# Moving kept-value stores, mask rows and past-key/value loads between queues in an 8-core decoder step

## What was changed

GpSimd's list loses the load of past keys, the wait for the nine key stores and the load of past values. It loads the mask rows into a tile of their own, laid over `whi`, whose last reader is the last `("V", 0)` chunk, and it issues the nine stores of kept values as soon as the past values are in. ScalarE issues the load of past keys after chunk 37 and that of past values after the `SB` exponentials (c = 67), and waits for the key stores ahead of its first copy into `mask_sb`. TensorE spreads the masks two chunks later (parts 1 and 2) and one chunk later (part 3).

```diff
-MASKS_AT = {FIRST[("KA", 0)] + 1: (0,), T0 + 1: (1, 2), T0 + 4: (3,)}
+MASKS_AT = {FIRST[("KA", 0)] + 1: (0,), T0 + 3: (1, 2), T0 + 5: (3,)}
...
-        whi, wlo = sb("whi", [P, 2048], F32R), sb("wlo", [P, 2048], F32R)
+        (whi,), (mask_rows,) = overlay([("whi", [P, 2048], F32R)], [("mask_rows", [DT, SB_KEYS], F32)])
+        wlo = sb("wlo", [P, 2048], F32R)
...
             pool.wait_ge(chunk_done, LAST[("V", 0)] + 1)
-            pool.dma_start(kvc[:], a["kT_b"]).then_inc(kc_in, 16)
-            for k in range(4):
-                pool.wait_ge(keys_kept[k], 16 * len(range(k, NKEY, 4)))
-            pool.dma_start(mask_sb[0:DT], a["mask_sb"][0:DT]).then_inc(mask_in, 16)
+            pool.dma_start(mask_rows[:], a["mask_sb"][0:DT]).then_inc(mask_in, 16)
...
             pool.dma_start(o["v_new"], vnat[0:NO]).then_inc(v_stored, 16)
-            pool.wait_ge(scores, NU)
-            pool.dma_start(kvc[:], a["v_b"]).then_inc(vc_in, 16)
+            pool.wait_ge(vc_in, 16)
+            for b in range(NKEY):
+                skip, dst = keep_rows(b, slice(W, 2 * W))
+                pool.dma_start(dst, vc[skip:P, b]).then_inc(values_kept, 16)
...
-            def keep_values():
-                act.wait_ge(vc_in, 16)
-                for b in range(NKEY):
-                    skip, dst = keep_rows(b, slice(W, 2 * W))
-                    act.dma_start(dst, vc[skip:P, b]).then_inc(values_kept, 16)
-
...
                     at, lo, hi = MASK_SB[k - 1]
+                    if k == 1:
+                        for b in range(4):
+                            act.wait_ge(keys_kept[b], 16 * len(range(b, NKEY, 4)))
                     last = act.activation(mask_sb[0:64, lo:hi], bank[at][0:64, 0:hi - lo], ACT.Copy)
...
                     copy_keys(KEYS_AT[c - 1])
+                if c == LAST[("V", 0)] + 1:
+                    act.wait_ge(chunk_done, LAST[("V", 0)] + 1)
+                    act.dma_start(kvc[:], a["kT_b"]).then_inc(kc_in, 16)
                 if c in EXP_AT:
                     exps(EXP_AT[c])
+                    if EXP_AT[c] == NU - 1:
+                        act.wait_ge(scores, NU)
+                        act.dma_start(kvc[:], a["v_b"]).then_inc(vc_in, 16)
...
                 if c == ROWS_AT:
-                    keep_values()
                     act.wait_ge(values, NU)
...
-                    mm = spread(bank[at][0:64, 0:hi - lo], mask_sb[0:DT, lo:hi])
+                    mm = spread(bank[at][0:64, 0:hi - lo], mask_rows[:, lo:hi])
```

## The program it belongs to

```python
def project_inputs(x, pos, w_in):
    h = jnp.einsum('bsd,de->bse', x, w_in)
    qa, ka, va, qb, kb, vb, ga, gb = jnp.split(h, _col_splits(), axis=-1)
    ...  # q and k are rotated (rope)

def gathered_window_attn(q, kv_buf, dilation, sink=None):   # the new tokens
    Lb = kv_buf.shape[1] - T
    idx = Lb + np.arange(T)[:, None] - dilation * np.arange(B_KEYS)[None, :]
    g = jnp.take(kv_buf, np.clip(idx, 0, None).reshape(-1), axis=1)
    ...
    scores = jnp.where(valid[None, :, None, None, :], scores, NEG)
    p, lse = _softmax_stats(scores, sink_b)
    out = jnp.einsum('ntkgj,ntjkd->ntkgd', p.astype(vg.dtype), vg)

# in reference(): for each of three dilated groups, past rows and new rows are read,
# and the last rows of the buffer are returned as the new cache
for g, (win, dil) in enumerate(B_PATTERNS):
    buf = jnp.concatenate([b_caches[g][l], jnp.stack([kb[:, :, g], vb[:, :, g]], 2)], 1)
    o, lse = gathered_window_attn(qb[:, :, g, :, None, :], buf, dil)
    b_s[g].append(buf[:, buf.shape[1] - min(win, PAST_LEN + T):])
o_b = combine_dilations(outs, lses)
hs = finish_layer(hs, o_a, o_b, ga, gb, *rest)   # branches, gates, norm, MLP, norm
```

## The kernel as it stood

| | |
|---|---|
| time, median of three runs (lowest to highest) | 804.32 us (804.08 to 804.35) |
| profiled execution: its own time, span of the slowest core | 804.92 us, 803.1 us |
| spans of the eight cores | 796.7 to 803.1 us |
| TensorE busy | 613.2 us, 76% |
| VectorE, ScalarE, GpSimd busy | 114.1, 98.8, 19.8 us |
| moved by DMA | 261.05 MB, mean 325 GB/s |

### Profiler output for the unedited kernel

How to read it: one execution, slowest core, us unless ns; L and a number is a source line. 1 busy time by engine, 2 the same in 40 slices (tenths; PEclk the granted TensorE clock), 3 DMA queues, 4 the chain that set the end, 5 groups by cost and what they waited for, 6 DMA issues and landing times.

```text
span 803.1 us, 6835 instructions; the slowest of 8 cores (796.7 to 803.1 us)
## 1 busy us (share of the span) xinstructions
PE 613.2 (76%) x2882; PEld 229.9 (29%) x2882; DVE 114.1 (14%) x209; ACT 98.8 (12%) x179; POOL 19.8 (2%) x62
## 2 busy tenths in 40 slices
PE   4598995999929999199886777676767667666666
PEld 1365531643303443033231322121212112112121
DVE  0352521322103200031230000000000000000002
ACT  1322110221304141111200000000000000000001
POOL 5000000000020000000000000000000000000000
PEclk9799999999978999589989999999989999999999
DMA  8999999999998899999999999999999999999994
GB/s 261 343 344 228 333 331 333 342 312 336 337 322 277 298 308 332 329 330 333 346 341 348 326 341 344 341 334 332 345 344 342 344 330 342 348 342 336 342 343 164
DMA packets 38066, 261.05 MB, mean 325 GB/s; under 512 B 4516, under 2 KB 4572, under 8 KB 7892
## 3 DMA queue, kind: packets, MB, share of 16 engines
q1 hardware_dynamic: 34372, 247.71, 91.8%
q0 software_dynamic: 1008, 8.08, 3.9%
q10 hardware_dynamic: 2656, 4.82, 1.6%
HBM read 255.08 MB, written 7.73 MB: 327 GB/s over the span
## 4 chain that ended last, share of the span: by engine, by line
DMA 57%; PE 37%; issue 3%; ACT 2%; DVE 1%; SPq 0%; ACTq 0%
DMA s_raw<-in_w_dram 49%; PE psum L921 20%; DMA out_keep_b_dram<-s_kvc 5%; DMA s_raw<-in_x_oth_dram 3%; PE psum L933 3%; PE psum L946 3%; PE psum L947 2%; PE psum L952 2%; PE psum L1048 1%; PE psum L932 1%; PE psum L1169 1%; PE psum L1009 1%; PE psum L996 1%; PE psum L1136 1%; ACT s_whi L576 0%
## 5 line engine op out<-in xcount | busy, mean ns | idle before, releaser
L921 PE MATMUL psum<-s_raw,s_actT 128*40 128x512 f32 (+2 forms) x1088 | 269.9, 624 | 90.2 <-DMA s_raw<-in_w_dram 83.4
L921 PE MATMUL psum<-s_raw,s_uT 128*64 128x512 f32 (+1 forms) x512 | 124.0, 606 | 50.3 <-DMA s_raw<-in_w_dram 49.8
L921 PEld LDWEIGHTS psum<-s_raw,s_actT 128*40 128x40 f32 (+1 forms) x1088 | 74.8, 132 | 255.8 <-issue 145.2
L921 PEld LDWEIGHTS psum<-s_raw,s_uT 128*64 128x64 f32 (+1 forms) x512 | 30.5, 127 | 130.0 <-issue 128.8
L823 DVE TENSOR_TENSOR s_scratch<-psum,s_vecs 128x160 f32<-128x160 f32 x16 | 5.2, 325 | 358.1 <-PE psum L1223 358.1
L558 ACT ACTIVATE s_ue<-psum 104x512 f32<-104x512 f32 x16 | 9.6, 597 | 359.5 <-PE psum L921 359.5
L921 PE MATMUL psum<-s_raw,s_oT 128*40 128x512 f32 x96 | 23.9, 651 | 17.5 <-DVE s_gates L664 17.5
L946 PE MATMUL psum<-s_whi,s_xol 128*112 128x512 f32 (+1 forms) x96 | 35.1, 376 | 1.9 <-ACT s_whi L576 1.9
L947 PE MATMUL psum<-s_whi,s_xoh 128*112 128x512 f32 (+1 forms) x96 | 34.0, 365 | 0.0
L921 PE MATMUL psum<-s_raw,s_mT 128*40 128x512 f32 x128 | 29.8, 596 | 1.4 <-DMA s_raw<-in_w_dram 1.4
L840 DVE TENSOR_TENSOR s_wlo<-s_raw,s_whi 128x2048 fp32r<-128x2048 f32 x10 | 22.9, 2292 | 52.6 <-ACT s_whi L576 52.6
(11 more groups left out here) (219 smaller groups left out, 335.1 us busy)
## 6 DMA issues: line engine op xcount, KB each, us to landing
s_raw<-in_w_dram SPq DMA_DIRECT2D x233, 1024.0 KB, 28.1
s_kvc<-in_kT_b_dram POOLq DMA_DIRECT2D x1, 2304.0 KB, 16.4
s_kvc<-in_v_b_dram POOLq DMA_DIRECT2D x1, 2304.0 KB, 13.5
out_keep_b_dram<-in_cache_b_dram POOLq DMA_DIRECT2D x1, 2048.0 KB, 19.2
s_raw<-in_x_oth_dram SPq DMA_DIRECT2D x2, 896.0 KB, 23.9
out_keep_b_dram<-s_kvc ACTq DMA_DIRECT2D x7, 256.0 KB, 26.0
out_keep_b_dram<-s_mask_sb ACTq DMA_DIRECT2D x4, 256.0 KB, 11.7
s_raw<-in_w_dram SPq DMA_DIRECT2D x2, 512.0 KB, 26.7
```

Of the source, the lines that this page charges most:

```text
L921: mm = pe.matmul(out[low:low + x.shape[-1], 0:cols], x, w[:, t], start=first and t < 2, stop=last and t >= tiles - 2)
```

## Expected

The prediction took the kernel to be bound by its weight stream: 5.0 us of DMA idle time saved, less a little lost again, gives 804.3 - 4.7 = 799.6 us, with a range of 796.5 to 804.0 us.

## On the chip

Faster: a run takes 0.56% less time than it did.

The changed kernel took 800.6 us (median of 7 runs, beside 805.14 us of the kernel before in the same runs). The ratio of the two is 0.9944, with a 95% interval of 0.9931 to 0.9958: 4.5 us faster, between 3.4 and 5.6. Only undisturbed runs are compared, and on the chip of the first three experiments five of the fourteen such runs of the kernel before lie at 814 to 815 us and nine at 804 to 807 us, so the ratios from there have wide intervals, can be some 0.4% too low, and their traces carry more weight.

What follows compares the result with a forecast made beforehand.

Steps and rivals of the forecast that it cites:

- first stall: TensorE waits 14.98 us, ending with the mask spread, as mask rows load only behind the key stores; predicted to go.
- The kernel is bound by its weight stream: Whole kernel: a TensorE stall costs only if it lasts until all ten buffers are full and the DMA engines idle.
- The wait for the key stores: Moves to ScalarE, two chunks later; expected to cost TensorE 3 us at most.
- Both idle times: DMA idle in the 10 us after the first stall, 2.6 us, and at 270 to 280 us, 2.4 us; both go.
- Shortening the second stall: Stall hanging on the 36.46 us in which value stores land; DMA share behind it 1.02, so shortening brings nothing.
- The late load of past values: Issued about 5 us later against the exponentials, but lands in some 13.5 us, before the value products need it.
- that rival: Value stores on GpSimd's queue land in twice 36.46 us; DMA idles about 9 us, ending about 808 us; slower overall 0.10.
- The sum: Whole kernel: 5.0 us of DMA idle time goes, a little is lost again; 804.3 - 4.7 = 799.6 us.

Runs made afterwards that it cites:

- the first three experiments: Mask rows and later mask spread alone, 0.9914; queue changes without them, 1.0036; changed kernel with a first stall of about 9 us put back, 0.9937; all ratios to before.
- the mask part alone: Against the kernel before: only mask rows in their own tile, later mask spread, ScalarE waiting for the key stores; ratio 0.9914, again beside the changed kernel 0.9956.
- the second set of runs: No edit: changed kernel and the kernel with only its mask changes, again on one chip beside the kernel before; ratios 0.9976 and 0.9956.
- the queue part: Against the changed kernel: mask rows again loaded behind the key stores; past loads on ScalarE, value stores on GpSimd kept; 1.0036, with past values loaded at the old moment 1.0035.

## Looking back

### Why the prediction was right, and where its sum was off

The main cause is the mask rows. Given a place of their own, they no longer wait behind the key stores; TensorE's first stall of 14.98 us disappears, the ring of ten weight buffers no longer runs full, and the DMA engines no longer fall idle behind it. The DMA idle time, which is (1 - DMA share) times the length of a stretch in the mean of the eight cores, went from 5.7 to 0.3 us between 165 and 345 us. With that part of the change alone the kernel took 0.9956 of the time before (0.9943 to 0.9968), and the whole change took 0.9976 (0.9959 to 0.9994) on the same chip. The other parts alone bought nothing: with the load of past keys on ScalarE, the value stores on GpSimd and the load of past values at its old moment the kernel took 1.0035 (1.0019 to 1.0051), and with both loads on ScalarE 1.0036 (0.9993 to 1.008).

Point by point:

- The kernel is bound by its weight stream, and a stall of TensorE costs only once the ring is full. Right in kind. In the kernel before the DMA share was 1.00 through the stall itself, and 0.74 and 0.76 in two stretches behind it. When a stall of 9.3 us (mean of the cores) was put back into the changed kernel, the idle time right behind it stayed at 0.1 us, where 14.9 us had cost 2.7 us. HBM Reference of the Trainium skill (Specifications (TRN2)) gives about 358 GB/s to each core when both cores of a pair stream. The trace agrees roughly: 338 to 343 GB/s at a share of 1.00 from 400 to 760 us of the kernel before, here with all eight cores streaming.
- The wait for the key stores moves to ScalarE and costs TensorE 3 us at most. Right: ScalarE waits 8.5 us, and TensorE is busy for 27.79 of the 28 us from 222 us on.
- Both idle times go, 5.0 us. Right: 2.7 and 2.5 us before (means of the cores), 0.1 and 0.1 us after. That the second goes too depends on the whole lead: with the stall of 9.3 us put back, 2.3 us of idle time at 270 to 290 us were there again, and 0.2 us on the core with the shortest stall, 7.8 us. A likely reason, argued and not shown, is the 9.03 us of scores over the past keys there, in which TensorE frees no buffer, met by a ring that the stall had just filled. A slow clock can do the same without a stall: with the mask part alone, two cores at a clock of about 0.8 had some 5 and 3 us there.
- Shortening the second stall, in which ScalarE waits for the value stores, brings nothing. Right: the mask part alone left that wait at 21.6 us and was no slower than the whole change, in which it is 10.5 us; with the masks as before and the wait cut from 23.1 to 5.0 us the kernel was no faster.
- The late load of past values does no harm. Right in the changed kernel, where the DMA share at 270 to 280 us is 0.97, though the load took 16.0 us to land and not 13.5. As I read it, that holds only because the ring isn't full there. With the masks as before, the late load left the DMA idle for 3.8 us at 270 to 290 us, against 2.5 us before and 2.4 us when it was issued at the old moment.
- The value stores on GpSimd's queue might land in twice the time. They did not: in the changed kernel the wait for them ends at 307.9 us, 28.3 us after the first issue, against 41.4 us before (296.8 to 338.2 us). The 9 us of idle time in that rival were not worked out from a row, and added to 799.6 us they give nearer 809 than 808 us.
- The sum, 5.0 us less a little. The idle time is the right term, but 0.3 us for what is lost again is too little: about 2 us were lost at the end of the program, as the windows below show. The first comparison gave 4.5 us, the second set of runs 1.9 us; the forecast of 799.6 us fits the first, and the second gives 802.4 us by its ratio (804.32 x 0.9976). That 4.7 us met 4.5 us so closely is in part luck.

What the forecast left out is TensorE's clock, which is part of the price of the first stall. In the kernel before, core 0, the granted clock is 1.00 (2.4 GHz) up to 228 us and 0.50 (1.2 GHz) from 230 to 246 us, after TensorE had done nothing since 224.9 us. A window of the stall, and from the chain seven matmuls of one shape ahead of the stall and behind it, with the scores over the past keys:

```profile
230.00:240.00 10.00, 0.11 (x2) 0.14 (x4) 0.00 (x0) 0.00 (x0) 5.21 (x30) 0.50 1.00 322
```

```profile
223.04 1.86 PE psum L921 x7
...
243.51 3.36 PE psum L921 x7
...
268.52 9.03 PE psum L1048 x47
```

From the end of the stall to the first buffer that came free, at 246.9 us, the mask spread and one chunk's matmuls took 7.0 us; in the changed kernel, at a clock of 1.00, they take 3.8 us. The DMA share fell to 0.65 from 244 to 245 us and to 0.06 in the next. An estimate from these figures: at the full clock the buffer would have come free at about 243.7 us, ahead of that fall, and most of the idle time right behind the stall would not have come about. No run holds the clock up, so this isn't shown. The length of the stall counts as well: in the stall of 9.3 us the clock fell too (the mask spread took 3.62 us on every core, as before), and there the idle time was 0.1 us.

Where a part of the gain went can be read at the other end of the program. Windows of the last weights of the changed kernel, core 6:

```profile
778.00:780.00 2.00, 2.00 (x12) 0.63 (x10) 0.00 (x0) 0.60 (x1) 0.00 (x0) 1.00 0.88 272
780.00:782.00 2.00, 2.00 (x12) 0.60 (x10) 0.00 (x0) 0.00 (x0) 0.00 (x0) 1.00 0.70 285
782.00:784.00 2.00, 2.00 (x12) 0.56 (x8) 1.29 (x2) 0.00 (x0) 0.00 (x0) 1.00 0.27 107
784.00:786.00 2.00, 0.40 (x2) 0.00 (x0) 0.01 (x1) 0.60 (x1) 0.00 (x0) 1.00 0.06 18
```

And the kernel before, core 0:

```profile
786.00:788.00 2.00, 2.00 (x10) 0.56 (x10) 0.00 (x0) 0.00 (x0) 0.00 (x0) 1.00 0.95 358
788.00:790.00 2.00, 2.00 (x12) 0.55 (x8) 1.30 (x2) 0.00 (x0) 0.00 (x0) 1.00 0.96 399
790.00:792.00 2.00, 1.49 (x8) 0.47 (x8) 0.00 (x0) 0.60 (x1) 0.00 (x0) 1.00 0.58 234
```

Before, the sixteen DMA engines of this core ended almost together: the share is 0.96 until the last load that TensorE waits for lands at 790.7 us. After, most were done by 783 us, and only a share of 0.06, as much as one engine of sixteen, was left when that load landed at 786.1 us. The idle time from 770 us to that landing is an estimate for the cores off the chain, with the 12.4 us that lie between it and the end of the span on both of these cores; in the mean it rose from 0.6 to 2.7 us. So of 5.4 us of idle time won in the middle, about 2 us were lost at the end. DMA: Bandwidth & Descriptors of the Trainium skill (Why a DMA increments its semaphore by 16 and not by 1) says that the engines of one transfer finish independently and that only the full count means that all has landed; the trace agrees, as the last load here waits while no more than one engine's share is busy.

The whole stream, counted the same way from its start to that last landing, bears the account out. The mean span of the eight cores goes with the DMA idle time in every profile. What is left, the time in which the DMA engines move the same bytes, stays within 1.5 us, so the idle time accounts for nearly all of the differences in the mean:

| one profile each, us | mean span | DMA idle time | difference |
|---|---|---|---|
| kernel before | 800.4 | 9.6 | 790.8 |
| changed kernel, first and second profile | 795.9, 795.3 | 5.8, 5.2 | 790.0, 790.1 |
| mask part alone, first and second profile | 798.6, 796.2 | 8.3, 5.1 | 790.4, 791.1 |
| both loads on ScalarE, value stores on GpSimd, masks as before | 806.0 | 15.4 | 790.6 |
| the same with the load of past values at its old moment | 800.0 | 10.1 | 789.9 |
| changed kernel with a stall of 9.3 us put back | 799.2 | 9.6 | 789.6 |

The measured time is that of the slowest core, and here the cores differ. With the queue part and the load of past values at its old moment, the mean of the eight spans over the counted runs is 1.0 us above the kernel before, about the 0.9 us by which the idle time between 165 and 345 us grew (5.7 to 6.6 us). The slowest core is 2.6 us above in the means of these runs, as its span lies 4.6 us over the mean span and not 3.0.

Open: why the engines end unevenly (the kernels with the masks as before had 0.6, 0.7 and 2.8 us of it, so a full ring doesn't decide it), why the queue part alone spreads the cores further apart, and why it lengthens the first stall from 14.9 to 15.8 us. Open too is why the whole change took 1.8 us (0.3 to 3.3) more than the mask part alone on the same chip, with equal idle times.

### What to carry to other kernels

In a kernel that streams its weights, price a stall not by its length but by the time in which the DMA share drops behind it: here a stall of 15 us cost 2.7 us right behind it and 2.5 us some 30 us later, one of 9.3 us cost 0.1 and 2.3 us in these places, and cutting 18 us from another stall, behind which the share was 1.02, bought nothing that shows. Count in the work between the end of the stall and the first buffer that comes free: here it ran at half the clock and took 7.0 us in place of 3.8. A small load that waits behind large stores only because it shares their buffer is cheap to free. Test the parts of a bundled change alone: here one part carried the gain, and the rest bought nothing alone and probably took some of the gain back in the whole. With a full ring, a load issued some 5 us later went with 1.4 us more of DMA idle time.

### What the runs showed of the hardware

- TensorE's granted clock fell from 1.00 to 0.50 in its stall of 14.98 us and was back at 1.00 from 248 us; seven matmuls of one shape took 3.36 us in between and 1.86 us ahead of it.
- The DMA engines of one core need not end together: in the changed kernel a share of 0.06, as much as one of sixteen, was all that ran for the last 2 us before the last weight load on the chain landed, and this uneven end was worth 0.6 to 3.3 us in the means of the profiles.
- The same nine stores of past values landed faster from GpSimd's queue than from ScalarE's: 18.8 against 26.0 us (medians of the seven of 256 KB), beside the same weight stream. The moment isn't the reason: issued from ScalarE's queue at 279.0 us, where GpSimd issued them at 279.6 us, they took 25.8 us.
- The gain differed between two sets of runs: 0.9944 (0.9931 to 0.9958) and 0.9976 (0.9959 to 0.9994), though the changed kernel's DMA idle time between 165 and 345 us was 0.3 and 0.1 us.
